# Expert weights in transfers of 1 MB, with gate and up places refilled by halves

### Which function is being tuned?

```python
# 4 groups x 8 experts, D = 1024, hidden 512; each token takes one group and its best 2 experts
def expert_block(args):
    xb, e = args
    return (jax.nn.silu(xb @ w_gate[e]) * (xb @ w_up[e])) @ w_down[e]

y_slots = lax.map(expert_block, (x_slots, block_expert)).reshape(cap, d)
y_assign = y_slots[dest] * g_sorted[:, None].astype(h.dtype)
y = jax.ops.segment_sum(y_assign, tok_sorted, num_segments=t)
```

### What does the change do?

Every expert piece is loaded by two transfers of 1 MB, each half of the k blocks of all 128 partitions; a partition's 16 KB of a piece lie together in memory, so a half is 8 KB of it. The wait of TensorE counts both (32 in place of 16). A new semaphore, half, is counted up by the up product of the fourth k block of a side. For two pieces whose places were held by gate and up pieces of the same side, SyncE waits for half, starts the first halves of both, then waits for the end of the side as before and starts the second halves. Places that held down pieces are still refilled when the down product is done, now by two transfers in a row.

```diff
+        HALVES = 2 * 4
+
+        def half_used(n):
+            pair, idx = n // PER_PAIR, n % PER_PAIR
+            return 2 * pair + idx // 2 + 1 if idx < 4 else None
...
-            def expert_piece(layer, e0, n, first):
+            def expert_piece(layer, e0, n, first, halves=(0, 1)):
...
-                sp.dma_start(dst, src[e]).then_inc(w_loaded[f"moe{layer}"][slot], 16)
+                for half in halves:
+                    ks = slice(half * dst.shape[1] // 2, (half + 1) * dst.shape[1] // 2)
+                    sp.dma_start(dst[:, ks], src[e][:, ks]).then_inc(w_loaded[f"moe{layer}"][slot], 16)
+
+            def by_release(ns, held):
+                while ns:
+                    together = ns[:2] if len(ns) > 1 and half_used(held(ns[0])) is not None \
+                        and half_used(held(ns[0])) == half_used(held(ns[1])) else ns[:1]
+                    yield together
+                    ns = ns[len(together):]
...
+                for ns in by_release(list(range(MOE_RING + 1, TURN)), held_first):
+                    used = half_used(held_first(ns[0]))
+                    if used is not None:
+                        sp.wait_ge(M["half"], used)
+                        for n in ns:
+                            expert_piece(layer, 0, n, True, (0,))
+                    m = piece_last(held_first(ns[0]))
+                    sp.wait_ge(M[f"full{4 + m % 4}"], m // 4 + 1)
+                    for n in ns:
+                        expert_piece(layer, 0, n, True, (0, 1) if used is None else (1,))
...
                 with sp.Fori(0, last) as i:
                     g = ((i + 1) % GROUPS) * PER_GROUP
-                    for n in range(TURN):
-                        m = piece_last((n - MOE_RING) % TURN)
-                        sp.wait_ge(moe[layer][f"full{4 + m % 4}"],
-                                   i * PER_BANK + (m // 4 + 1 + (PER_BANK if n >= MOE_RING else 0)))
-                        expert_piece(layer, g, n, False)
+                    for ns in by_release(list(range(TURN)), held_later):
+                        this = ns[0] >= MOE_RING
+                        used = half_used(held_later(ns[0]))
+                        if used is not None:
+                            sp.wait_ge(M["half"], i * HALVES + (used + (HALVES if this else 0)))
+                            for n in ns:
+                                expert_piece(layer, g, n, False, (0,))
+                        m = piece_last(held_later(ns[0]))
+                        sp.wait_ge(M[f"full{4 + m % 4}"], i * PER_BANK + (m // 4 + 1 + (PER_BANK if this else 0)))
+                        for n in ns:
+                            expert_piece(layer, g, n, False, (0, 1) if used is None else (1,))
...
-                        pe.wait_ge(w_loaded[seg][slot], (i * ROUND_TRIPS + moe_arrivals(n, first)) * 16)
+                        pe.wait_ge(w_loaded[seg][slot], (i * ROUND_TRIPS + moe_arrivals(n, first)) * 32)
...
+                                if k == KD // 2 - 1:
+                                    mu.then_inc(M["half"], 1)
```

More of the change, by code:

```diff
@@ L425, in program @@
         moe = [{n: sem(f"moe{l}_{n}") for n in ["picked", "gated", "full4", "full5", "full6", "full7", "read4", "read5", "read6",
-                                                "read7", "silu", "y_hi", "scattered", "dve", "x_ready", "part1", "rest1", "part2", "parts"]}
+                                                "read7", "silu", "y_hi", "scattered", "dve", "x_ready", "half", "part1", "rest1", "part2", "parts"]}
                for l in range(DEPTH)]
@@ L712, in expert_piece @@
                     dst = piece(slot, KD, DE)
-                sp.dma_start(dst, src[e]).then_inc(w_loaded[f"moe{layer}"][slot], 16)
+                for half in halves:
[7 more added lines that the diff above has]
+                    ns = ns[len(together):]
             def experts(layer):
-                for n in (3, MOE_RING, 0, 5, MOE_RING - 1, 1, 2, 4, 6, *range(MOE_RING + 1, TURN)):
+                M = moe[layer]
+                for n in (3, MOE_RING, 0, 5, MOE_RING - 1, 1, 2, 4, 6):
                     if n < RING:
@@ L724, in experts, with held_first @@
                         sp.wait_ge(conv_lo, 4 * (layer + 1))
-                    elif n == MOE_RING - 2:
+                    else:
                         emptied(sp, ("out1", layer, 7))
-                    else:
-                        m = piece_last(n - MOE_RING - (1 if n <= 2 * MOE_RING else 0))
-                        sp.wait_ge(moe[layer][f"full{4 + m % 4}"], m // 4 + 1)
                     expert_piece(layer, 0, n, True)
+                def held_first(n):
+                    return n - MOE_RING - (1 if n <= 2 * MOE_RING else 0)
@@ L731, in experts, with held_later @@
                 sp.wait_ge(trips_ready, layer + 1)
                 last = sp.value_load(trips_i[0:1, 1:2], min_val=GROUPS - 1, max_val=GROUPS * ROUNDS - 1)
+                def held_later(n):
+                    return (n - MOE_RING) % TURN
                 with sp.Fori(0, last) as i:
                     g = ((i + 1) % GROUPS) * PER_GROUP
-                    for n in range(TURN):
-                        m = piece_last((n - MOE_RING) % TURN)
-                        sp.wait_ge(moe[layer][f"full{4 + m % 4}"],
-                                   i * PER_BANK + (m // 4 + 1 + (PER_BANK if n >= MOE_RING else 0)))
-                        expert_piece(layer, g, n, False)
+                    for ns in by_release(list(range(TURN)), held_later):
[9 more added lines that the diff above has]
+                            expert_piece(layer, g, n, False, (0, 1) if used is None else (1,))
```

### Where does the old version spend its time?

The page is one execution under the profiler, slowest core; times in us unless marked ns, Lnnn a source line. Parts: engine busy times, 40 slices in busy tenths (PEclk is TensorE's granted clock), DMA queues, the critical chain, the costliest instruction groups (busy, mean ns, idle before and its releaser), DMA issues.

```text
span 1896.7 us, 28661 instructions
## 1 busy us (share of the span) xinstructions
PE 1839.5 (97%) x11394; PEld 1251.7 (66%) x11394; DVE 851.9 (45%) x1921; ACT 683.8 (36%) x1319; POOL 276.9 (15%) x249
## 2 busy tenths in 40 slices
PE   8999999999999999999999999999999999999998
PEld 8874444434447884444444345888999978889997
DVE  5863111211115772122111124557785655678755
ACT  5632111111114631111111112546874544577654
POOL 1500000000000410000000001873000057800000
PEclk9999999999999999999999999999999999999999
DMA  8569999999997378999999997453525754534353
GB/s 300 215 261 415 416 427 426 430 428 429 428 429 261 140 326 357 420 427 427 429 428 429 427 430 269 152 200 133 175 73 175 257 198 149 191 114 142 125 169 132
DMA packets 121432, 557.61 MB, mean 294 GB/s; under 512 B 5008, under 2 KB 49584, under 8 KB 96240
## 3 DMA queue, kind: packets, MB, share of 16 engines
q1 hardware_dynamic: 119696, 551.51, 73.3%
q10 hardware_dynamic: 1440, 4.36, 0.6%
q0 software_dynamic: 192, 0.30, 0.1%
HBM read 555.11 MB, written 1.05 MB: 293 GB/s over the span
## 4 chain that ended last, share of the span: by engine, by line
PE 60%; DMA 3%; ACT 2%; DVE 2%; issue 2%; POOL 0%; SPq 0%; POOLq 0%; DVEq 0%; ACTq 0%
PE bank L2410 7%; PE bank L2441 5%; PE bank L2559 3%; PE bank L2561 3%; PE bank L2560 3%; PE bank L2538 3%; PE bank L2539 3%; PE bank L2540 3%; DMA ring<-w_up_dram 3%; PE bank L2412 3%; PE bank L2657 3%; PE bank L2508 2%; PE bank L2141 2%; PE bank L2575 1%; PE bank L2384 1%
## 5 line engine op out<-in xcount | busy, mean ns | idle before, releaser
L2410 PE MATMUL bank<-ring,work 128*64 128x512 f32 x544 | 242.6, 601 | 11.1 <-issue 11.1
L1722 DVE TENSOR_TENSOR work<-work,bank 64x512 f32<-64x512 f32 x64 | 43.9, 685 | 439.6 <-ACT work L1045 439.5
L2412 PE MATMUL bank<-ring,work 128*64 128x512 f32 x512 | 228.9, 602 | 0.0
L805 POOL TENSOR_TENSOR stat<-stat,power 128x1 f32<-128x1 f32 (+1 forms) x18 | 10.8, 602 | 1439.1 <-DVE stat L1294 960.1
L857 POOL TENSOR_TENSOR w_lo<-ring,w_hi 128x512 fp32r<-128x512 f32 (+1 forms) x160 | 208.7, 1322 | 53.4 <-ACT w_hi L1095 50.9
L1045 ACT ACTIVATE work<-bank 64x512 f32<-64x512 f32 x64 | 37.9, 592 | 466.0 <-PE bank L2412 466.0
L1095 ACT CAST w_hi<-ring 128x512 fp32r<-128x512 f32 (+1 forms) x208 | 123.1, 607 | 117.9 <-PE bank L2561 81.5
L2441 PE MATMUL bank<-ring,work 128*64 128x512 f32 x480 | 155.8, 595 | 1.8 <-ACT work L1050 0.4
L2410 PEld LDWEIGHTS bank<-ring,work 128*64 128x64 f32 x544 | 73.1, 138 | 122.8 <-issue 120.9
L1941 DVE TENSOR_TENSOR w_lo<-ring,w_hi 128x512 fp32r<-128x512 f32 (+1 forms) x176 | 116.0, 678 | 75.8 <-ACT w_hi L1209 75.3
L1738 DVE SCALAR_TENSOR_TENSOR act_hi<-bank,stat,act_hi 128x512 fp32r<-128x512 f32 x64 | 48.1, 751 | 211.2 <-ACT act_hi L1055 211.2
(11 more groups left out here) (361 smaller groups left out, 4608.8 us busy)
## 6 DMA issues: line engine op xcount, KB each, us to landing
ring<-w_in_dram SPq DMA_DIRECT2D x34, 2048.0 KB, 9.1
ring<-w_gate_dram SPq DMA_DIRECT2D x34, 2048.0 KB, 20.1
ring<-w_up_dram SPq DMA_DIRECT2D x32, 2048.0 KB, 25.5
ring<-w_down_dram SPq DMA_DIRECT2D x30, 2048.0 KB, 25.4
ring_tail<-w_down_dram SPq DMA_DIRECT2D x18, 2048.0 KB, 22.9
work<-w_gate_dram SPq DMA_DIRECT2D x16, 2048.0 KB, 21.2
work<-w_up_dram SPq DMA_DIRECT2D x16, 2048.0 KB, 25.6
ring_tail<-w_up_dram SPq DMA_DIRECT2D x16, 2048.0 KB, 26.7
```

The costliest lines, as they stand in the source:

```text
L2410: pe.matmul(m_bank(m)[gate, :], lhs, wg[:, k], start=(k == 0), stop=(k == KD - 1), skip_group_check=True)
L2412: mu = pe.matmul(m_bank(m)[up, :], lhs, wu[:, k], start=(k == 0), stop=(k == KD - 1), skip_group_check=True)
```

### What were the times without the change?

| | before |
|---|---|
| median of 3 runs | 1898.58 us |
| profiled execution, its time | 1898.4 us |
| its span | 1896.7 us |
| TensorE busy | 1839.5 us (97%) |
| bytes moved by DMA | 557.61 MB, mean 294 GB/s |
| chain that ended last | PE 60%, DMA 3% |

### Did it help?

Run time stayed within half a per cent, up by 0.38%.

The changed kernel takes 1905.22 us (median of 6 runs, 1904.62 to 1908.95) against 1898.82 us of the kernel before in the same comparison: a ratio of 1.0038, with a 95% interval of 1.0028 to 1.0048. It is 6.4 us slower; the forecast was 1907 us, 8.4 us slower. The profiled execution took 1905.56 us with a span of 1903.7 us.

A forecast was written before the change was run, and what follows sets the result against it. The prediction took the saturated expert weight stream to bound the kernel: 1898.6 us, plus 11 us for smaller packets, less 2.4 us for the earlier refill, gives 1907 us, with a range of 1896 to 1915 us.

The forecast's parts named there:

- the stream sets the end: While the experts are worked through: the weight stream, DMA engines fully busy at 427 GB/s, bounds the time, TensorE waiting for weights.
- a packet has a cost beside its bytes: Expert weight stream: 9 ns per packet beside the bytes, so two packets of 8 KB take 623 ns against 614, 1.5% more.
- The rival: Expert stream: 8 KB packets stream at the full 427 GB/s and only the gap goes, 1896 us; no separate chance given.
- that term: Smaller packets over the saturated 372 us of each layer: 5.5 us slower per layer, 11 us in both.
- What the earlier refill gives back: Near the start, where the queue runs dry: half of 2.5 us lost transfer time, estimated 1.2 us per layer, 2.4 us both.
- a lead won at the start is lost again: At places that down pieces held, not freed earlier: part of the 2.5 us gap stays, an earlier lead is lost there.

### Why was the prediction right?

**The main cause.** The weights of the experts stream at the full rate of the DMA queue through nearly the whole of both expert stages, and the change cuts a partition's 16 KB into two packets of 8 KB, which stream 1.5% slower: in the same 200 us (250 to 450 us) the changed kernel moved 84.28 MB and the kernel before 85.56 MB. With the weights merely laid out as runs of 8 KB, still one transfer of 2 MB per piece and no earlier refill, the kernel took 1912.4 us against 1898.4 (ratio 1.0071, interval 1.0054 to 1.0088). With twice the transfers but packets of 16 KB it took 1899.3 us (1.0006, interval 0.9996 to 1.0015). So the packets make the loss, and not the transfers. The refill by halves works against it: without it, but with the same transfers of 1 MB, the kernel took 1911.2 us, with it 1905.2.

**That the stream sets the end: right.** TensorE's waits at the first gate product of a side grew from 12.4 to 17.2 us in layer 0 and from 13.0 to 15.6 us in layer 1, while its busy time in the two stages did not grow (862.3 and 862.1 us). The two stages, from first gate product to last scatter, are 7.1 us longer (3.1 and 4.0), and the span 7.0 us.

**That a packet has a cost beside its bytes, read off the trace before: right.** The prediction drew a line through packets of about 1.6 KB in the stretch where the w_in weights stream, behind the experts, and packets of 16 KB in the expert stretch and read 9 ns per packet from it. The runs put three points on this line. Per DMA engine, 16 KB take 16 x 16384 B / 427.8 GB/s = 612.8 ns as one packet, 622.1 ns as two (421.4 GB/s) and 640.5 ns as four (409.25 GB/s): 9.3 ns for the one packet more and 9.2 ns for each of the three. The packets of 2 KB before, 1155 to 1160 us, fit too:

```profile
DMA packets 960, 1.93 MB, mean 387 GB/s; under 512 B 16, under 2 KB 16, under 8 KB 960
```

That is 677.4 ns for eight, again 9.2 ns for each packet more. The rival, that 8 KB packets stream like 16 KB ones, is refuted; it would have left the kernel at 1896 us.

The Trainium skill has a number of the same kind: "DMA: Bandwidth & Descriptors", in the section on the measured bandwidth (HBM to SBUF), gives about 10.5 ns per packet for a floor of 64 packets, on another issuing path; the runs here have 9.2 ns. The same section's rule is to batch transfers to at least 1 MiB for at least 75% of the peak, and its row for 1 MB has 341 GB/s, on that other path too. By that row transfers of 1 MB would stream at 341 GB/s; here transfers of 1 MB with 16 KB packets, several queued, moved 428 GB/s like those of 2 MB, and the measurement decides.

**The size of that term: 11 us forecast, 12.0 to 12.7 measured** (stages without the earlier refill, against before). The per cent was right, and so is the term as far as the rate goes: the rest of the measured size is not rate. In layer 1 the stage grew by 7.5 us with transfers of 1 MB and no earlier refill. What the weight queue moved in layer 1 from the start of the stage to the first gate product of the last side, for the kernel before (in 428.99 us), for those transfers without the earlier refill (in 436.52 us) and for the changed kernel (in 432.95 us), as packets, MB and share:

```profile
q1 hardware_dynamic: 12303, 179.28, 98.5%
```

```profile
q1 hardware_dynamic: 24724, 180.10, 99.2%
```

```profile
q1 hardware_dynamic: 24584, 179.08, 99.7%
```

The 85 pieces that have to be refilled until then are 178.3 MB (2.097 MB each), so what is moved beyond that belongs to later pieces. At 421.4 GB/s the 0.82 MB between the first two are 1.9 us; 5.6 us are left for the slower stream, where the prediction had 5.5 us per layer. A count of these 85 pieces at either rate would make it 6.3 us (416.7 us at 427.8 GB/s, 423.0 at 421.4), but that is a bound: a slower stream also runs dry for less (40 to 70 us into this stage 412 GB/s before, 421 without the earlier refill). With four packets of 4 KB the same count gives 18.9 us per layer, 37.8 in both; the time grew by 40.8 us (one run).

**Layer 0 is no clean comparison.** In the kernel with transfers of 1 MB and no earlier refill the granted clock of TensorE was 1.00 in the first 20 us of that stage; in the kernel before and in the changed kernel it fell to 0.50 (the level of 1.2 GHz) at about 148 us. First the changed kernel, then the one with transfers of 1 MB and no earlier refill:

```profile
148.00:152.00 4.00, 4.00 (x12) 1.31 (x11) 0.24 (x3) 0.00 (x0) 0.00 (x0) 0.59 1.01 428
```

```profile
148.00:152.00 4.00, 3.79 (x24) 2.21 (x25) 1.55 (x9) 0.58 (x1) 0.00 (x0) 1.00 1.01 426
```

The kernel before has 0.61 there. In all three TensorE had been idle for 1.7 us in the few us before, so that does not tell them apart; in the last one a stretch at 0.50 lay ahead of the stage, at 120 to 122 us. The first transfer into a place that a down piece held starts 25.7 us into the stage in the two with the fall and 24.0 us in the one without, and 24.0 us in layer 1 of all three. So 1.7 us in layer 0 go with the clock and not with the edit: the 4.5 us by which that stage grew with transfers of 1 MB and no earlier refill would be 6.2, an estimate. There is one profile of each kernel; what puts the fall here or there is not shown.

**What the earlier refill gives back: 2.4 us forecast, 5.0 measured.** This is the term that was mis-sized. The stages with it are 1.4 us (layer 0) and 3.6 us (layer 1) shorter than without it; with the 1.7 us of the clock layer 0 has 3.1 us, an estimate, so the layers hardly differ. The prediction's step was that a lead won at the start is lost again where the queue waits for places that down pieces held, and that 1.2 us per layer stay. It holds for the stream: the first refill starts 3.4 us before the side is over, with the change the queue still falls to 354 GB/s between 150 and 160 us and to 341 between 180 and 190, until SyncE starts transfers into places of down pieces, and of the 3.6 us in layer 1 only 1.2 us are lead. The other 2.4 us are the 1.02 MB (180.10 against 179.08) that the queue need not have moved before the last side starts, for which the prediction had no term. Why the earlier refill lets fewer bytes of later pieces in before the last side's own are complete is open; no run isolates it.

**The sum.** 11 - 2.4 = 8.6 us was forecast, 12.0 - 5.0 = 7.0 us is what the stages show, and the medians say 6.4. Taken as above, from the start of a stage to its last side, the changed kernel needs 3.1 us (layer 0) and 4.0 us (layer 1) more than the kernel before, for 0.61 and 0.20 MB less: the slower stream with its lead costs 4.5 and 4.4 us, 9.0 us in all, close to the 8.6 forecast. The 1.9 us between that and the stages come from the amount moved ahead of the last side, on which the prediction did not count.

### What carries over to other kernels?

Where a weight stream is already saturated, ask of every split what it does to the contiguous run of a partition: here halving the run cost 1.5% of the rate while halving the transfer at the same run cost nothing that can be measured. Refilling a place earlier gives the stream a lead only where the queue runs dry, at the head of such a stage, and here 1.2 of 3.4 us of lead were left at the end of one; if pieces are to be freed in parts, price the smaller packets over all the bytes of the stage against the microseconds at its head. The price of a packet could be read before the change from two stretches of one trace that stream packets of different sizes.

### What did the runs show that was not expected?

In the late turns SyncE's issues themselves become long where packets are small. In the kernel before nearly every transfer takes it 0.33 to 0.43 us to start, in the late turns too:

```profile
511.62 0.33 SPq L713 DMA_DIRECT2D work<-w_down_dram  x1
512.04 0.38 SPq L713 DMA_DIRECT2D ring<-w_down_dram  x1
```

In the kernel after, most of the transfers of 1 MB take about 2 us there:

```profile
511.43 1.98 SPq L722 DMA_DIRECT2D work<-w_down_dram  x1
513.51 2.07 SPq L722 DMA_DIRECT2D ring<-w_down_dram  x1
```

With two packets of 8 KB per partition in one transfer of 2 MB it is up to 4 us:

```profile
497.26 3.98 SPq L713 DMA_DIRECT2D ring_tail<-w_up_dram  x1
...
507.05 3.83 SPq L713 DMA_DIRECT2D work<-w_up_dram  x1
```

With twice the transfers at 16 KB packets, two issues in a row take 1.1 to 1.2 us together there, so the number of transfers alone does not do it; that the packets waiting in the queue do is a reading that no run tested. No cost is seen here: the changed kernel moved 420 GB/s from 200.91 to 230.91 us, while its issues were still short, and 422 GB/s from 430.91 to 530.91 us. What bounds the queue was not tried.
